# Fewer unread TensorE products, late loads in another order, and the scatter moved into the down products

### What is the reference?

```python
h = rmsnorm(x, g_pre_ffn) * (1.0 + sc_ffn) + sh_ffn
logits = h @ router_w + router_b            # 288 x 32
top_vals, top_idx = lax.top_k(logits, 4);  gates = softmax(top_vals)
# for each expert e and the tokens x_blk that chose it:
gu = x_blk @ w_gu[e] + b_gu[e]              # 1024 -> 2048
gate, up = minimum(gu[:, :1024], 7), clip(gu[:, 1024:], -7, 7)
y = ((up + 1) * gate * sigmoid(1.702 * gate)) @ w_down[e] + b_down[e]   # 1024 -> 1024
out[token] += y * gate_of_token
x = x + gt_ffn * rmsnorm(out, g_post_ffn)
```

### Which lines change?

Four parts: two runs of products whose result nobody reads (`keep_warm`) are shorter; the loads and stores late in the mixer stand in another order; the steps of the routing stand in another order on TensorE and VectorE; and `scatter(i)` stands ahead of the second half of the round's down products, where it stood behind them.

```diff
                     for k in range(KT):
+                        if k == KT // 2:
+                            scatter(i)
                         if k % 4 == 0:
                             dn = slot_d(landed(4 + k // 4))
                         for q in range(NQ):
...
                     last.then_inc(s["y_ps"], 1)
-                    scatter(i)
...
             sp.wait_ge(s["mix_ps"], 4)
+            store_x1(2)
+            load(1, 3)
             for q in range(NQ):
                 sp.dma_start(bgu_rows[NE * q:NE * q + NE], b_gu[0]...).then_inc(s["bgu_in"], 16)
-            load(1, 3)
-            store_x1(2)
             sp.wait_ge(s["side_st"], 128 + 64)
             load(1, 4)
...
-            keep_warm(2, 3)
+            keep_warm(2, 1)
...
-            keep_warm(0, 5)
+            keep_warm(0, 2)
             logit_parts(0, 6, 7)
             transposes_x2(2, 4)
             logit_sums(0, 7)
             sample_logits(1)
-            pe.wait_ge(s["lg_sb"], 2)
-            back(0, 6)
             pe.wait_ge(s["lg_sb"], 3)
             pe.wait_ge(s["s_new"], 2 * H)
             logit_parts(2, 1, 2)
+            back(0, 6)
+            logit_sums(2, 2)
             back(2, 4)
-            logit_sums(2, 2)
...
-            top_experts(0, 7)
-            top_experts(1, 1)
+            logits_of(0, 7)
+            logits_of(1, 1)
+            top_experts(0)
             parts_of_logits(2, 1)
-            top_experts(2, 2)
+            top_experts(1)
+            logits_of(2, 2)
+            top_experts(2)
```

More of the change, by code:

```diff
@@ L2359, in parts_of_logits, with logits_of, top_experts @@
                 v.tensor_copy(lgT, bank(b)[:, 0:P]).then_inc(s["lg_sb"], 1)
-            def top_experts(i, b):
+            def logits_of(i, b):
+                v.wait_ge(s["router_ps"], (2, 3, 5)[i])
+                v.tensor_copy(lg[:, CHUNKS[i], :], bank(b)[:, 0:NE]).then_inc(s["lg_sb"], 1)
+            def top_experts(i):
                 c = CHUNKS[i]
-                v.wait_ge(s["router_ps"], (2, 3, 5)[i])
-                v.tensor_copy(lg[:, c, :], bank(b)[:, 0:NE]).then_inc(s["lg_sb"], 1)
                 v.wait_ge(s["lg_sb"], (2, 3, 5)[i])
```

### What did one profiled run look like?

How to read it: one execution, slowest core, us unless ns; L and a number is a source line. 1 busy time by engine, 2 the same in 40 slices (tenths; PEclk the granted TensorE clock), 3 DMA queues, 4 the chain that set the end, 5 groups by cost and what they waited for, 6 DMA issues and landing times.

```text
span 1182.7 us, 31897 instructions
## 1 busy us (share of the span) xinstructions
PE 1013.7 (86%) x11950; PEld 479.9 (41%) x11951; DVE 399.0 (34%) x1168; ACT 173.3 (15%) x470; POOL 122.5 (10%) x321
## 2 busy tenths in 40 slices
PE   7999999998997698997599998998665899999864
PEld 5778767453332233332133243333221333333421
DVE  2146876863331132331133332332111333332313
ACT  4252233340010001000000011000000000001102
POOL 0140130101010010010000110011000000010100
PEclk9999999999999799998899999999988999999997
DMA  9998739999999999999999988999999999999996
GB/s 326 305 347 289 260 94 334 358 376 419 426 430 426 429 430 426 429 430 427 429 430 427 428 356 355 429 428 428 429 428 428 429 428 428 429 428 428 429 428 276
DMA packets 76838, 463.07 MB, mean 392 GB/s; under 512 B 11899, under 2 KB 30145, under 8 KB 52154
## 3 DMA queue, kind: packets, MB, share of 16 engines
q1 hardware_dynamic: 73951, 461.85, 95.3%
q10 hardware_dynamic: 2851, 0.71, 0.3%
HBM read 455.56 MB, written 6.98 MB: 391 GB/s over the span
## 4 chain that ended last, share of the span: by engine, by line
PE 62%; DMA 18%; DVE 9%; SPq 5%; issue 4%; DVEq 1%; ACT 0%; ACTq 0%
PE psum L686 26%; PE psum L705 14%; DMA weights<-in_w_gu 12%; PE psum L1084 5%; PE psum L661 4%; DMA work<-in_w_down 4%; SPq L976 3%; PE psum L638 2%; PE psum L655 2%; PE psum L1385 2%; PE psum L1047 1%; DMA weights<-in_w_ada 1%; DVE work L2497 1%; DVE work L2502 1%; DVE work L2499 1%
## 5 line engine op out<-in xcount | busy, mean ns | idle before, releaser
L686 PE MATMUL psum<-weights,work 128*32 128x512 f32 x2928 | 347.7, 615 | 97.2 <-DMA weights<-in_w_gu 51.3
L686 PEld LDWEIGHTS psum<-weights,work 128*32 128x32 f32 x2928 | 92.6, 111 | 320.4 <-issue 240.5
L705 PE MATMUL psum<-weights,work 128*32 128x256 f32 x2624 | 163.8, 401 | 34.8 <-DVE work L2511 32.0
L2497 DVE STREAM_TRANSPOSE work<-psum 128x256 f32<-128x256 f32 x53 | 23.8, 450 | 427.0 <-PE psum L686 424.2
L705 PEld LDWEIGHTS psum<-weights,work 128*32 128x32 f32 x2624 | 84.8, 115 | 108.2 <-issue 56.4
L1902 ACT ACTIVATE work<-work x53 | 22.1, 416 | 510.8 <-DVE work L2501 510.8
L2521 DVE STREAM_TRANSPOSE work<-work 128x288 f32<-128x288 f32 x53 | 25.4, 479 | 194.0 <-PE psum L661 194.0
L638 PE MATMUL psum<-work 128*32 128x257 f32 (+1 forms) x1296 | 87.9, 383 | 2.7 <-ACT work L1899 2.7
L1084 PE MATMUL psum<-work,weights 128*128 128x288 f32 x320 | 81.4, 410 | 0.0
L1084 PEld LDWEIGHTS psum<-work,weights 128*128 128x128 f32 x320 | 59.7, 190 | 17.4 <-issue 1.8
L638 PEld LDWEIGHTS psum<-work 128*32 128x32 f32 (+1 forms) x1296 | 37.6, 109 | 67.3 <-issue 58.5
(11 more groups left out here) (411 smaller groups left out, 899.7 us busy)
## 6 DMA issues: line engine op xcount, KB each, us to landing
weights<-in_w_gu SPq DMA_DIRECT2D x112, 2048.0 KB, 37.0
weights<-in_w_down SPq DMA_DIRECT2D x48, 2048.0 KB, 39.6
work<-in_w_gu SPq DMA_DIRECT2D x16, 2048.0 KB, 37.9
work<-in_w_down SPq DMA_DIRECT2D x16, 2048.0 KB, 43.4
weights<-in_w_ada SPq DMA_DIRECT2D x12, 2048.0 KB, 12.9
weights<-in_w_in SPq DMA_DIRECT2D x5, 2048.0 KB, 14.2
weights<-in_w_out SPq DMA_DIRECT2D x2, 2048.0 KB, 7.8
out<-weights SPq DMA_DIRECT2D x12, 256.0 KB, 5.0
```

What stands on the lines that cost most here:

```text
L686: last = mm(bank(GB)[SLOTS * n:SLOTS * n + SLOTS, :].rearrange("p (a x) -> p a x", a=4), xTm[:, k, :], gu[:, k % 2, n], start=k == 0, stop ...
L705: last = mm(bank(YB)[SLOTS * q:SLOTS * q + SLOTS, 0:QW], hT[:, k, :], dn[:, k % 4, QW * q:QW * q + QW], start=k == 0, stop=k == KT - 1)
L2497: v.transpose(features, of_slots[0]).then_inc(s["hid_step"], 1)
```

### What were the times without the change?

| | |
|---|---|
| time, median of 3 runs | 1183.76 us (1183.17 to 1184.18) |
| the profiled execution | 1184.81 us, span 1182.7 us |
| TensorE matmul busy | 1013.7 us (86%) |
| VectorE / ScalarE busy | 399.0 us / 173.3 us |
| moved by DMA | 463.07 MB, mean 392 GB/s |
| wait of line 686 for `w_gu` loads | 51.3 us |

### What was expected?

Weight loads were taken to bound the expert phase, TensorE only where places come free too late, once behind a five-round expert. Terms 6.6 - 1.2 - 0.9 - 0.5 = +4.0 gave 1187.8 us, range 1183.0 to 1191.5.

### What happened to the run time?

Slower: a run takes 0.53% more time than it did.

The changed kernel takes 1191.1 us (median of 6 runs, 1188.16 to 1193.93), beside 1184.17 us for the kernel before: a ratio of 1.0053, 95% interval 1.004 to 1.0065, which is 6.3 us longer (4.7 to 7.7).

What follows compares the result with a forecast made beforehand.

Steps and rivals of the forecast that it cites:

- Each step waits about 1.1 us: Between rounds of one expert, with the scatter inside, nothing covers ScalarE's second step: TensorE waits about 1.1 us each time.
- Six such steps lie ahead of the idle of DMA, and all of it becomes longer idle: Chain up to 711 us, behind the five-round expert: six steps of 1.1 us make 6.6 us, all longer idle DMA.
- The reordered loads and the rest of the front give 1.7 us back: Before the experts: storing x1 ahead of the load fills slack at 250 to 255 us, -1.2 us; rest of front -0.5.
- 0.9 us comes back at the very end: At the kernel's end one 1.6 us scatter leaves the path, uncovering 1.1 us and a small copy: about -0.9 us.
- The strongest way to not slower: Shorter mixer runs and reordered loads bring first expert's loads some 5 us forward, giving 1183 us; faster 0.13, same 0.22.

### Why was the prediction right, and which of its terms were off?

The forecast was a slowdown of 4.0 us, to 1187.8 us, from four terms: 6.6 us for moving the scatter, 1.2 us back for the reordered loads, 0.5 us back for the rest of the front (all that the change does ahead of the experts), and 0.9 us back at the very end. Measured were 6.3 us (4.7 to 7.7), 1191.1 us. The way and the mechanism were right, but the sum came out 2.3 us too small and lies below the measured interval. With the sizes that the runs showed for its terms, 7.8 us for six steps of 1.3 us, 0.7 us for the whole front and 0.9 us at the end, it gives 6.2 us.

The main cause is the scatter's new place. After a round's down products ScalarE moves the next hidden values and scales the output, and the next round's products wait for both; the scatter behind the products used to cover those two steps. Between the halves it covers nothing, and TensorE waits 1.18 us at each of the 21 steps between rounds of one expert, 24.8 us in all. With the scatter put back and all else of the change kept the kernel took 1183.64 us beside 1183.87 us; with the scatter moved and nothing else changed, 1192.32 us, which is 9.2 us longer.

- *Each step waits about 1.1 us.* Right in kind, too small in size. The wait is 1.18 us, and breaking the products in two adds some 0.2: two halves of 1.93 and 1.91 us stand where one run took 3.59. A round grew from 5.23 us to 6.62. The stretch that counts, from the second set of gate and up products of expert 12 to the first products of expert 15, holds six steps and grew by 7.75 us, 1.3 us a step. With only the sample part of the scatter between the halves, and the prompt part left as a cover, the products were as broken and the kernel was only 2.0 us longer (0.2 to 3.7): it is the lost cover that costs.
- *Six such steps lie ahead of the idle of DMA, and all of it becomes longer idle.* Right. This is the stretch behind which, after an expert of five rounds, DMA runs out of loads. DMA's idle time there, from 680 to 720 us, rose from 8.95 to 15.3 us, by 6.35, against 6.6 forecast. That the two numbers lie so close is in part luck: the six steps made 7.75 us, and 1.4 us came off because the products ahead of the stretch ran at a higher clock in this trace than in the one of before. The place matters more than the number: moved in the even experts alone, which hold five of the six steps, 15.4 us of waits cost 7.9 us (6.3 to 9.5); in the odd ones, which hold one, 9.5 us of waits cost 1.3 (0 to 2.5). DMA's idle time in that stretch rose by 7.0 us in the one and by 1.1 us in the other, so nearly all of either loss lies there.
- *The reordered loads and the rest of the front give 1.7 us back.* This term was too large, or at least isn't to be seen: without the moved scatter the change was worth 0.7 us (1.7 less to 0.4 more). The window from 250 to 255 us, whose empty 12% the reordered store was to fill, went from a DMA share of 0.88 to 1.13; but with the old order of loads and the scatter moved in some way it stood between 0.91 and 1.06, so that share differs from trace to trace without the reordering. The load for which TensorE waits near 588 us landed at 588.54 us with the front alone, against 588.92. In the changed kernel it landed at 586.47, and I took that for the front's gain ahead of the runs; the kernel with the same front and the scatter put back has it 2.1 us later, and on the old front it landed between 587.02 (scatter moved everywhere) and 590.12 us (scatter moved in the last 16 experts). So that difference doesn't show a gain of the front; what makes the landing differ from trace to trace stays open.
- *0.9 us comes back at the very end.* Right where the last load is what TensorE waits for: from its landing to the end took 16.5 us before (1166.19 to 1182.7) and 15.6 in the changed kernel (1170.42 to 1186.0); with the scatter put back it took 16.5 again (1165.79 to 1182.3).
- *The step that was missing:* TensorE's backlog at the end. The steps after the idle were put at nothing, as loads are queued there. But they use up the time that TensorE spent waiting for loads after 1120 us, 8.5 us before, 5.6 us with the scatter put back and 0.4 us with the change. With the scatter moved and nothing else changed, the last load lay there 2 us before TensorE came to it. With the scatter moved only in the last 16 experts, the kernel took 1.3 us more, between 0.4 us less and 3.1 us more. So a cost of up to 3 us there is possible and not shown. Something is left out of the terms even so: sized as above, they give 6.9 us for the scatter alone, where 9.2 (7.2 to 11.2) were measured.
- *The strongest way to not slower,* a gain of some 5 us from the front that the loads carry through to the end, did not happen: without the moved scatter the change was worth 0.7 us.

### What carries over to other kernels?

Before work is moved out of a gap, look at what runs on the other engines while it stands there: the scatter did its own 1.64 us of work and hid 1.18 us of ScalarE's at no cost. Here a new wait cost most where TensorE was what the next load depended on: 24.8 us of new waits in the kernel made 6 us of time, most of it from six of the 21 waits. So count the waits on such a stretch before those of the kernel. Elsewhere, with the loads queued, waits are not free without limit: nine of them in the last 16 experts took TensorE's own waiting at the end from 8.5 to 0.4 us, and with the scatter moved and nothing else changed, TensorE came to the last load 2 us after it had landed.

### What did the runs show of the hardware that was not expected?

The same 16 products take 1.97 us in one trace and 3.69 us in another, by TensorE's granted clock. They are those behind the load that lands near 588 us. Before, the mean granted clock was 0.60 from 584 to 588.9 us and 0.58 from 588.9 to 592.4, so most of that time was at 1.2 GHz of the two levels of 1.2 and 2.4, and the products took 3.37 us, behind a wait of 2.13 us. In the changed kernel they came after a wait of 1.29 us, the clock stood at 1.00 from 588.9 us on, and they took 1.97 us. That made 1.4 of the 3.85 us by which the changed kernel entered the stretch earlier. The length of the wait doesn't explain it: with the scatter moved in the experts of even number the wait was 1.25 us, the clock 0.50, and the products took 3.69 us. Of the other kernels, the one with the scatter alone and the one with it in the last 16 experts had 1.97 us there too, while the remaining three had 3.2 to 3.6. The Trainium skill, "TensorE: Matmul & The Clock Gate", Part 1, says that the count of products at the low clock varies between runs of one kernel. No run here repeats one kernel's trace, so this is not shown; but the kernel before and the one with the scatter moved in the last 16 experts have the same steps up to there, and had 3.37 and 1.97 us.

While loads are queued, the rate is 426 to 429 GB/s in windows of 30 to 100 us of all these traces, as in those from 300 to 330 and from 1000 to 1100 us; windows of 10 us and less differ more, up to the 439 shown for 690 to 700 us of the changed kernel. The Trainium skill, "DMA: Bandwidth & Descriptors", Bandwidth, gives 425 GB/s for a load of 16 MB on one core, there issued from GpSimd, and a ceiling of 435; the traces of the long windows agree, with loads of 2 MB issued by SyncE.
